# Hybrid mLSTM and latent-attention trunk on one core: a low part and two high parts issued earlier at the start of the second mixer

## The chip, the cores and the metric

One core of one Trainium2 chip runs the whole program. The metric is the device time of one execution in microseconds (us); lower is better.

## The reference, cut to what matters

Two residual layers on x of 256 tokens by 2048 float32 values, each a token mixer followed by a top-2 mixture of 16 experts. The change lies between the experts of layer 0 and the first heads of layer 1's mixer, multi-head latent attention (MLA).

```python
def mla_mixer(xn, w_in, kv_norm, w_ukv, q_norm, k_norm, w_out):
    ...
    p = xn @ w_in
    q = p[..., :H * dqk].reshape(bsz, s, H, dqk)
    ckv = p[..., H * dqk:H * dqk + MLA_KV_RANK]
    k_rope = p[..., H * dqk + MLA_KV_RANK:]
    kv = (rmsnorm(ckv, kv_norm) @ w_ukv).reshape(bsz, s, H, MLA_NOPE + MLA_DV)
    ...
    k = jnp.concatenate([k_nope, jnp.broadcast_to(k_rope[:, :, None, :], (bsz, s, H, MLA_ROPE))], axis=-1)
    q = rmsnorm(q, q_norm)
    k = rmsnorm(k, k_norm)
    ...

def reference(x, ...):
    for i in range(DEPTH):
        ...
        x = x + y
        x = x + moe_ffn(rmsnorm(x, norm_ffn[i]), router_w, router_b, moe_w_gate[i], moe_w_up[i], moe_w_down[i])
    return x
```

## The kernel before, in words

Every engine has its own hand-written instruction stream; semaphores are the only order between them.

**Weight units.** The weights of the mixers' projections come in units of 512 rows by 512 columns (384 columns for a query pair), each loaded by the SP queue into one of eight ring buffers. A float32 product is made of three passes of matmuls in a reduced format: a high part of the weights with the high part of the tokens (XTH), the high part of the weights with the low part of the tokens (XTL), and the low part of the weights with XTH. `high(s)` on ScalarE copies ring unit s to one of two buffers HI (line 1234); it waits until the unit has landed and until TensorE has used unit s - 2, which had the same buffer. `low(s)` on VectorE subtracts HI from the ring unit in place, giving LO (line 1595); it waits for `high(s)`. `token_unit` on TensorE (line 690) runs the three passes of a unit: for each, four row groups by two token tiles, that is eight matmuls. In the first four units of the second mixer the pass with LO comes before the pass with XTL.

**Names of units.** S_CKV to S_CKV + 3 are the compressed kv's units (512 columns). S_PAIRS + 5i to S_PAIRS + 5i + 3 are the query units of head pair i, S_PAIRS + 5i + 4 is its kv unit, which multiplies the compressed key (CKH and CKL, its high and low part) with its up-projection.

**The end of layer 0's experts.** The last pair's outputs are scattered back to the tokens in four blocks of 512 columns. VectorE adds each block to X (`add_block`, two instructions, line 1926). As blocks are ready, TensorE turns them (`turn_final`, eight transposes, line 662), VectorE multiplies the turned tiles by the norm's gain (`final_turned`, line 1605), ScalarE copies them to XTH (`final_high`, line 1393) and GpSimd subtracts to get XTL (line 629, two instructions per block). `squares` on ScalarE (line 1369) sums squares of each finished block. After the four kv units TensorE multiplies the rope key's columns (lines 667 to 669), then query units 0 and 1.

**The rope key and the compressed key.** ScalarE copies the compressed kv out of PSUM (line 1466) and VectorE norms it. Behind query unit 1, TensorE turns the rope key (line 1166, which counts `krope_done` to 2) and the compressed kv (line 1172, eight transposes). ScalarE copies the turned rope key (line 1474). VectorE multiplies the turned compressed key by its gain (line 2075), ScalarE copies it to CKH (line 1479), VectorE subtracts to get CKL (line 2079). The kv unit of head pair 0 waits for CKL and for the rope copies.

**Layer 1's experts.** Their loads use the ring buffers and others as they come free. The SP queue issues each when TensorE has used the unit that was there, counted by `unit_used`, or when the attention output's low parts are made (`ot_ready`).

Of the kernel before, what the change touches and what calls it, by code (L numbers as in the profile page):

```python
# [152 lines left out]
S_CKV = U_MOE0  # L153
S_PAIRS = S_CKV + 4
# [18 lines left out]
def pair_turn(l, i):  # L173

    return LAYER_PAIRS * l + i + (OVER_PAIRS if i >= MIDDLE else 0)
# [28 lines left out]
def trunk(nc, w, out):  # L204
# [8 lines left out]
    with ctx:  # L213
# [5 lines left out]
        def sem(name):  # L219
            if name not in sems:  # L220
                sems[name] = ctx.enter_context(nc.semaphore(name))
            return sems[name]
# [172 lines left out]
        def vec4(at):  # L395
            return VEC[:, at:at + 4].unsqueeze(2).broadcast_to([P, 4, P])

        def ps4(bank):
            return PS[:, bank, :].rearrange("p (a b) -> p a b", a=4)

        def unit_arrived(eng, u):

            eng.wait_ge(sem(f"unit_loaded_{PLACE[u]}"), 16 * TURN[u])
# [34 lines left out]
        def stream(s):  # L438

            return s if s < S_CKV else s - S_CKV + U_CKV  # L440

        def width(s):

            return PAIR_Q if S_PAIRS <= s < S_BOUT and (s - S_PAIRS) % 5 < 4 else UNIT_C
# [773 lines left out]
        def _(act):  # L1218
# [9 lines left out]
            def high(s):  # L1228

                u, n = stream(s), width(s)  # L1230
                unit_arrived(act, u)
                if s >= 2:
                    act.wait_ge(sem("unit_used"), stream(s - 2) + 1)
                act.activation(HI[s % 2][:, :, 0:n], ring[PLACE[u]][:, :, 0:n], ACT.Copy).then_inc(sem("hi_ready"), 1)  # L1234
# [234 lines left out]
            act.activation(KRX, PS[0:ROPE, 0, 0:SEQ], ACT.Copy).then_inc(sem("krope_copied"), 1)  # L1469
            act.wait_ge(sem("ckv_means"), 1)  # L1470
            act.activation(SSQ[:, 4:6], SSQ[:, 2:4], ACT.Sqrt).then_inc(sem("ckv_roots"), 1)
            act.wait_ge(sem("krope_done"), 2)
            for t in range(NT):
                last = act.activation(b_["KR"][:, t, :], PS[:, 0, t * ROPE:(t + 1) * ROPE], ACT.Copy, scale=RST[:, t:t + 1])
            last.then_inc(sem("krope_copied"), 1)
            high(S_PAIRS + 2)
            for t in range(NT):
                act.wait_ge(sem("ckt_tmp"), t + 1)
                act.activation(CKH[:, :, t * P:(t + 1) * P], b_["T"][:, t, :].rearrange("p (a b) -> p a b", a=4), ACT.Copy)\
# [2 lines left out]
            def q_copy(i):  # L1482
                act.wait_ge(sem("unit_used"), U_PAIRS + 5 * i + 4)
                if i:
                    act.wait_ge(sem("qk_normed"), 2 * i)
                for t in range(NT):
                    act.activation(b_["QP"][:, t, :], PS[:, 6 + t, 0:PAIR_Q], ACT.Copy,
                                   scale=RST[:, t:t + 1]).then_inc(sem("q_read"), 1)

            def kv_copy(i):  # L1490
                act.wait_ge(sem("unit_used"), U_PAIRS + 5 * i + 5)
                for t in range(NT):
                    act.activation(b_["KVP"][:, 2 * (i % 2) + t, :], PS[:, 4 + t, :], ACT.Copy).then_inc(sem("kv_read"), 1)

            def roots(i):
                act.wait_ge(sem("qk_means"), i + 1)
                act.activation(b_["RT"], b_["SS"], ACT.Sqrt).then_inc(sem("qk_roots"), 1)

            def heads_copy(i):
                for p in range(2):  # L1500
                    act.wait_ge(sem("nope_turned"), 2 * i + p + 1)
                    act.activation(QKN[p], PS[:, 2 * p, :], ACT.Copy).then_inc(sem("nope_ready"), 1)
                act.wait_ge(sem("rope_turned"), i + 1)
                act.activation(QKR, PS[:, 1, :], ACT.Copy).then_inc(sem("rope_ready"), 1)

            def exps(i):
                for p in range(2):
                    act.wait_ge(sem("max_ready"), 2 * i + p + 1)
                    for t in range(NT):
                        act.activation(PR[p][:, t, :], PS[:, 2 * p + t, 0:SEQ], ACT.Exp,  # L1510
                                       bias=SM[:, p, t:t + 1], accum_out=SM[:, p, 2 + t:3 + t]).then_inc(sem("exp_done"), 1)

            def probs_copy(i):
                for p in range(2):
                    act.wait_ge(sem("probs_turned"), 2 * i + p + 1)
                    act.activation(PT[p], PS[:, 2 * p, :].rearrange("p (a b) -> p a b", a=2), ACT.Copy)\
                        .then_inc(sem("pt_ready"), 1)

            def o_copy(i):
                for p in range(2):  # L1520
                    h = 2 * i + p
                    act.wait_ge(sem("o_done"), h + 1)
                    act.activation(b_["OT"][:, h, :], PS[:, 2 * p, 0:SEQ], ACT.Copy).then_inc(sem("o_copied"), 1)

            def out_high(g):
                act.wait_ge(sem("o_copied"), 4 * g + 4)
                act.activation(XTH[:, 4 * g:4 * g + 4, :], b_["OT"][:, 4 * g:4 * g + 4, :], ACT.Copy).then_inc(sem("ot_hi"), 1)

            for i in range(N_PAIR):
                s = S_PAIRS + 5 * i  # L1530
                if i:
                    high(s + 1)
                    kv_copy(i - 1)
                    high(s + 2)
                    if i >= 2:
                        probs_copy(i - 2)
                    roots(i - 1)
                high(s + 3)
                if i >= 2:
                    o_copy(i - 2)  # L1540
                high(s + 4)
                if i:
                    heads_copy(i - 1)
                high(s + 5)
                q_copy(i)
                if i == N_PAIR - 1:
                    for g in range(3):
                        out_high(g)
                if i:
                    exps(i - 1)  # L1550
# [29 lines left out]
        def _(dve):  # L1580
# [10 lines left out]
            def low(s):  # L1591

                u, n = stream(s), width(s)
                dve.wait_ge(sem("hi_ready"), s + 1)
                tt(LO[PLACE[u]][:, :, 0:n], ring[PLACE[u]][:, :, 0:n], HI[s % 2][:, :, 0:n], ALU.subtract)\  # L1595
                    .then_inc(sem("lo_ready"), 1)

            def final_turned(g):

                for t in range(NT):  # L1600
                    n = 2 * g + t
                    dve.wait_ge(sem("turned"), 8 + n + 1)
                    if n >= 4:
                        dve.wait_ge(sem("xt_ready"), 8 + n - 3)
                    tt(b_["T4"][:, n % 4, :].rearrange("p (a b) -> p a b", a=4), ps4(N2_BANKS[g] + t),
                       vec4(V_MIX + 16 + 4 * g), ALU.mult).then_inc(sem("xt_tmp"), 1)
# [296 lines left out]
            def experts(l):  # L1903
# [17 lines left out]
                def add_block(m, j, d, counted):  # L1921
                    for t in range(NT):
                        dve.wait_ge(sem(m + "scattered"), 8 * j + 2 * d + t + 1)
                        xs = X[:, t, d * UNIT_C:(d + 1) * UNIT_C]
                        bank = FINAL_BANKS[d] + t if counted == "x_final" else 2 + t
                        tt(xs, PS[:, bank, :], xs, ALU.add).then_inc(sem(counted), 1)  # L1926
# [84 lines left out]
                for d in range(1, 4):  # L2011
                    add_block(m, pair_turn(l, PAIRS - 1), d, "x_final")
                    if l == 0 and d == 1:
                        final_turned(0)
                    if l == 0 and d == 2:
                        low(S_CKV)
                        final_turned(1)
                if l == 0:
                    low(S_CKV + 1)
# [17 lines left out]
            rooted(0, SSQ[:, 6:8], 0)  # L2037
            route(0)
            experts(0)


# [117 lines left out]
            for i in range(N_PAIR):  # L2159
                s = S_PAIRS + 5 * i  # L2160
# [42 lines left out]
            rooted(2, SSQ[:, 6:8], 1)  # L2203
            route(1)
            experts(1)


# [41 lines left out]
```

## Time and profile before

| What | us |
|---|---|
| median of three runs | 1727.77 |
| lowest and highest run | 1727.18, 1729.4 |
| the profiled execution | 1728.72 |
| its span | 1727.1 |

| Engine | busy, us | share of the span |
|---|---|---|
| TensorE, matmuls | 1681.7 | 97% |
| TensorE, weight loads | 1077.2 | 62% |
| VectorE | 757.1 | 44% |
| ScalarE | 493.0 | 29% |
| GpSimd | 51.7 | 3% |

Times of the profile count from the start of the span. Layer 0's experts end at 896 us; the second mixer runs from there, and layer 1's experts to the end of the span. A row of a timeline gives the start, the length, the engine (PE is TensorE's matmuls, PEld its weight loads, ACT is ScalarE, DVE is VectorE, POOL is GpSimd, SPq the SP queue), the line, the operation with output and inputs, and how many instructions are merged; in brackets stands how long the engine sat idle before, and what ended that. Ends of matmuls are modelled and overlap the next start.

### The profile page before, as it was taken

The page shows a single profiled execution, that of the slowest core. Times are in us where ns is not written, and L with a number is a line of the kernel's source. Part 1 is how long each engine was busy: PE and PEld are TensorE (multiplying, and loading weights), DVE is VectorE, ACT ScalarE, POOL GpSimd, SP SyncE. Part 2 cuts the span into 40 slices and gives each one's busy share as a digit, 9 for nine tenths or more (in the row PEclk, how much of TensorE's full clock was granted, in tenths as well). Part 3 has the DMA queues.
Part 4 walks back from the last instruction along what each step waited for, and adds up shares of the span by engine and source line. Part 5 has one row for each costly group of instructions (what it writes and reads, how often), then busy time and mean ns, then how long its engine had stood idle before and what let it go on. Part 6 is the DMA issues. An engine that isn't in the chain of part 4 may idle for free.

```text
span 1727.1 us, 20986 instructions
## 1 busy us (share of the span) xinstructions
PE 1681.7 (97%) x8790; PEld 1077.2 (62%) x8790; DVE 757.1 (44%) x1278; ACT 493.0 (29%) x649; POOL 51.7 (3%) x32
## 2 busy tenths in 40 slices
PE   6999999999999999999999999999999999999998
PEld 6998777787444434443358999988754444444343
DVE  5775478754222222222246777775522222221222
ACT  5435455643200000000034566564330000000000
POOL 2000000000000000000022000010000000000000
PEclk9999999999999999999999999999999999999999
DMA  9655543356999999999994544454699999999997
GB/s 308 220 181 170 180 137 122 124 199 260 398 398 424 427 428 427 428 427 426 428 375 154 160 145 141 165 171 146 233 406 397 425 427 427 428 427 429 426 427 294
DMA packets 108728, 531.70 MB, mean 308 GB/s; under 512 B 12485, under 2 KB 29401, under 8 KB 77657
## 3 DMA queue, kind: packets, MB, share of 16 engines
q1 hardware_dynamic: 108256, 530.17, 78.0%
q8 instruction: 73, 1.20, 0.3%
q14 instruction: 23, 0.18, 0.0%
q10 hardware_dynamic: 344, 0.13, 0.0%
q0 software_dynamic: 32, 0.02, 0.0%
HBM read 528.20 MB, written 2.10 MB: 307 GB/s over the span
## 4 chain that ended last, share of the span: by engine, by line
PE 87%; DMA 8%; DVE 2%; ACT 1%; issue 0%; ACTq 0%; SPq 0%; DVEq 0%
PE PS L690 31%; PE PS L988 20%; PE PS L1020 13%; PE PS L950 7%; PE PS L784 5%; DMA DOUBLE<-in_moe_w_down 3%; DMA DOUBLE<-in_moe_w_up 3%; PE PS L963 2%; DMA WIDED<-in_moe_w_up 2%; PE PS L964 1%; PE PS L869 1%; PE PS L1153 1%; PE PS L1127 1%; PE PS L1132 0%; DVE LO L1595 0%
## 5 line engine op out<-in xcount | busy, mean ns | idle before, releaser
L988 PE MATMUL PS<-DOUBLE,AREA 128*64 128x512 f32 x1312 | 361.0, 598 | 5.4 <-DMA DOUBLE<-in_moe_w_up 5.4
L1595 DVE TENSOR_TENSOR LO<-ring,HI 128x2048 fp32r<-128x2048 f32 (+1 forms) x124 | 267.4, 2157 | 178.4 <-ACT HI L1234 178.1
L1234 ACT ACTIVATE HI<-ring 128x2048 fp32r<-128x2048 f32 (+1 forms) x124 | 223.6, 1804 | 270.5 <-PE PS L690 224.8
L988 PE MATMUL PS<-OVD,AREA 128*64 128x512 f32 x480 | 219.6, 603 | 8.7 <-issue 5.0
L1926 DVE TENSOR_TENSOR X<-PS,X 128x512 f32<-128x512 f32 x128 | 82.2, 685 | 317.6 <-PE PS L964 317.6
L988 PEld LDWEIGHTS PS<-DOUBLE,AREA 128*64 128x64 f32 x1312 | 110.4, 137 | 153.5 <-issue 153.0
L1020 PE MATMUL PS<-DOUBLE,AREA 128*64 128x512 f32 x640 | 170.0, 595 | 1.3 <-DMA DOUBLE<-in_moe_w_down 0.5
L690 PE MATMUL PS<-HI,XTH 128*128 128x512 f32 (+1 forms) x672 | 159.7, 379 | 1.8 <-ACT HI L1234 1.5
L690 PE MATMUL PS<-LO,XTH 128*128 128x512 f32 (+1 forms) x672 | 152.8, 369 | 0.8 <-DVE LO L1595 0.8
L690 PE MATMUL PS<-HI,XTL 128*128 128x512 f32 (+1 forms) x672 | 152.5, 368 | 0.0
L988 PEld LDWEIGHTS PS<-OVD,AREA 128*64 128x64 f32 x480 | 63.4, 138 | 134.0 <-issue 134.0
L950 PEld LDWEIGHTS PS<-AREA,XN 128*128 128x128 f32 x1024 | 118.3, 194 | 26.0 <-issue 24.3
L690 PEld LDWEIGHTS PS<-LO,XTH 128*128 128x128 f32 x672 | 122.8, 188 | 17.4 <-DVE LO L1595 1.3
L690 PEld LDWEIGHTS PS<-HI,XTL 128*128 128x128 f32 x672 | 122.9, 188 | 16.4
L690 PEld LDWEIGHTS PS<-HI,XTH 128*128 128x128 f32 x672 | 120.9, 188 | 19.4 <-ACT HI L1234 2.1
L1935 DVE TENSOR_TENSOR AREA<-PS,VFF 128x512 f32<-128x512 f32 x64 | 44.3, 692 | 200.7 <-PE PS L950 200.7
L950 PE MATMUL PS<-AREA,XN 128*128 128x128 f32 x1024 | 124.4, 280 | 1.4 <-DVE AREA L1911 1.4
L1413 ACT ACTIVATE AREA<-PS 128x512 f32<-128x512 f32 x16 | 9.6, 597 | 395.7 <-PE PS L988 395.7
L988 PE MATMUL PS<-WIDED,AREA 128*64 128x512 f32 x256 | 115.6, 595 | 0.0
L1423 ACT ACTIVATE Y_hi<-PS,AREA 128x512 fp32r<-128x512 f32 x64 | 44.0, 687 | 250.1 <-PE PS L1020 250.1
L1020 PE MATMUL PS<-OVD,AREA 128*64 128x512 f32 x256 | 113.8, 595 | 1.0
L1020 PEld LDWEIGHTS PS<-DOUBLE,AREA 128*64 128x64 f32 x640 | 53.1, 137 | 65.9 <-issue 63.1
(296 smaller groups left out, 1789.6 us busy)
## 6 DMA issues: line engine op xcount, KB each, us to landing
DOUBLE<-in_moe_w_gate SPq DMA_DIRECT2D x40, 2048.0 KB, 21.8
DOUBLE<-in_moe_w_down SPq DMA_DIRECT2D x30, 2048.0 KB, 22.9
ring<-in_a_w_in SPq DMA_DIRECT2D x48, 1024.0 KB, 5.1
DOUBLE<-in_moe_w_up SPq DMA_DIRECT2D x24, 2048.0 KB, 22.0
WIDED<-in_moe_w_up SPq DMA_DIRECT2D x13, 2048.0 KB, 22.6
OVD<-in_moe_w_up SPq DMA_DIRECT2D x12, 2048.0 KB, 20.5
ring<-in_b_w_in SPq DMA_DIRECT2D x32, 768.0 KB, 4.3
OVD<-in_moe_w_down SPq DMA_DIRECT2D x11, 2048.0 KB, 18.0
```

What stands on the lines that cost most here:

```text
L690: mm = pe.matmul(PS[:, banks[t], 0:n], lhs(k0 + kk, t)[part], weights[:, kk, 0:n], start=first and kk == 0 and p == 0, stop=last and kk == ...
L784: last = pe.matmul(PS[:, 4 * (b % 2) + ch, 0:SEQ], weights[:, kk, ch * P:(ch + 1) * P], tokens[:, k, :], start=k == 0 and p == 0, stop=k = ...
L869: pe.matmul(PS[:, (5, 2)[j % 2], 0:DV_A + 1], a_["DT"][:, d, c * P:(c + 1) * P], VA[:, c, h, 0:DV_A + 1], start=True, stop=True).then_inc( ...
L950: last = pe.matmul(PS[:, bank, k * P:(k + 1) * P], XN[:, t, c * P:(c + 1) * P], m_["SEL"][:, t, :], start=(t == 0), stop=(t == NT - 1))
L963: pe.matmul(PS[:, bank, :], SCT[:, t * P:(t + 1) * P], YH[:, d, :], start=True, stop=False)
L988: last = pe.matmul(PS[64 * e:64 * e + 64, up, :], m_["XG"][:, c, 64 * e:64 * e + 64], slot(units[e])[:, kk, :], start=(c == 0), stop=(c == ...
L1020: last = pe.matmul(PS[64 * e:64 * e + 64, 4 + d, :], m_["AT"][:, c, 64 * e:64 * e + 64], slot(units[e])[:, d, :], start=(c == 0), stop=(c ...
L1234: act.activation(HI[s % 2][:, :, 0:n], ring[PLACE[u]][:, :, 0:n], ACT.Copy).then_inc(sem("hi_ready"), 1)
L1423: act.activation(YH[:, d, :], PS[:, 4 + d, :], ACT.Copy, scale=m_["GS"])\
L1595: tt(LO[PLACE[u]][:, :, 0:n], ring[PLACE[u]][:, :, 0:n], HI[s % 2][:, :, 0:n], ALU.subtract)\
L1926: tt(xs, PS[:, bank, :], xs, ALU.add).then_inc(sem(counted), 1)
L1935: tt(m_["XG"][:, 4 * g:4 * g + 4, :], ps4(2 + g % 2), VFF[:, l, 4 * g:4 * g + 4].unsqueeze(2).broadcast_to([P, 4, P]), ALU.mult)\
```

## The change

Three instructions' places in hand-written orders change; no instruction is added or removed.

- VectorE: `low(S_CKV)` moves from behind the additions of block 2 to in front of them, behind group 0's turned copies.
- ScalarE: `high(S_PAIRS + 2)` moves from behind the rope key's copies to in front of the wait for the rope key's turns.
- ScalarE: `high(S_PAIRS + 3)` moves from behind the compressed key's copies (it was the first instruction of the loop over head pairs) to in front of them. In the loop it stays for i > 0.

```diff
@@ -1469,11 +1469,12 @@
             act.activation(SSQ[:, 4:6], SSQ[:, 2:4], ACT.Sqrt).then_inc(sem("ckv_roots"), 1)
+            high(S_PAIRS + 2)
             act.wait_ge(sem("krope_done"), 2)
             for t in range(NT):
                 last = act.activation(b_["KR"][:, t, :], PS[:, 0, t * ROPE:(t + 1) * ROPE], ACT.Copy, scale=RST[:, t:t + 1])
             last.then_inc(sem("krope_copied"), 1)
-            high(S_PAIRS + 2)
+            high(S_PAIRS + 3)
             for t in range(NT):
                 act.wait_ge(sem("ckt_tmp"), t + 1)
@@ -1535,7 +1536,7 @@
                     roots(i - 1)
-                high(s + 3)
+                    high(s + 3)
                 if i >= 2:
                     o_copy(i - 2)
@@ -2012,8 +2013,8 @@
                     if l == 0 and d == 1:
                         final_turned(0)
+                        low(S_CKV)
                     if l == 0 and d == 2:
-                        low(S_CKV)
                         final_turned(1)
```

## Rows read from the trace of the kernel before

**Rows 1.** The page, the chain that ended last: its shares by engine.

```profile
PE 87%; DMA 8%; DVE 2%; ACT 1%; issue 0%; ACTq 0%; SPq 0%; DVEq 0%
```

**Rows 2.** Stretches. Columns: stretch; its length, busy time of each engine; PEclk, DMA share, GB/s.

```profile
1500.00:1600.00 100.00, 97.92 (x508) 44.47 (x506) 23.09 (x39) 5.14 (x8) 0.00 (x0) 1.00 1.01 428
1266.00:1268.00 2.00, 1.40 (x6) 1.40 (x7) 0.75 (x4) 2.00 (x3) 0.00 (x0) 0.65 1.01 422
1268.00:1270.00 2.00, 2.00 (x12) 2.00 (x11) 0.00 (x0) 2.00 (x3) 0.00 (x0) 0.50 1.04 422
```

**Rows 3.** Waits of TensorE, 890 to 975 us: in total, times, longest.

```profile
PE PS L690 <- ACT HI L1234: 1.5, 2, 1.0
PE PS L690 <- DVE LO L1595: 0.8, 1, 0.8
PE PS L1112 <- DVE XN L2144: 0.7, 1, 0.7
```

**Rows 4.** Timeline of TensorE's matmuls, the first kv unit. Columns: start us, length us, instruction.

```profile
896.88 2.06 PE L690 MATMUL PS<-HI,XTH 128*128 128x512 f32 x8 [0.23 <-ACT XTH L1393]
899.78 2.11 PE L690 MATMUL PS<-LO,XTH 128*128 128x512 f32 x8 [0.84 <-DVE LO L1595]
901.73 1.98 PE L690 MATMUL PS<-HI,XTL 128*128 128x512 f32 x8
```

**Rows 5.** Timeline of VectorE, 895 to 908 us.

```profile
895.76 1.28 DVE L1926 TENSOR_TENSOR X<-PS,X 128x512 f32<-128x512 f32 x2
896.96 2.77 DVE L1595 TENSOR_TENSOR LO<-ring,HI 128x2048 fp32r<-128x2048 f32 x1
899.65 1.28 DVE L1605 TENSOR_TENSOR AREA<-PS,VEC 128x512 f32<-128x512 f32 x2
...
905.89 2.29 DVE L1595 TENSOR_TENSOR LO<-ring,HI 128x2048 fp32r<-128x2048 f32 x1 [0.17 <-ACT HI L1234]
```

**Rows 6.** Timeline of GpSimd, single instructions between 896 and 907 us.

```profile
896.29 1.29 POOL L629 TENSOR_TENSOR XTL<-AREA,XTH 128x512 fp32r<-128x512 f32 x1 [534.46 <-ACT XTH L1393]
...
897.53 3.35 POOL L629 TENSOR_TENSOR XTL<-AREA,XTH 128x512 fp32r<-128x512 f32 x1
...
906.46 2.87 POOL L629 TENSOR_TENSOR XTL<-AREA,XTH 128x512 fp32r<-128x512 f32 x1 [0.78 <-ACT XTH L1393]
```

**Rows 7.** Timeline of ScalarE, the high part of the first kv unit.

```profile
892.57 1.90 ACT L1234 ACTIVATE HI<-ring 128x2048 fp32r<-128x2048 f32 x1
```

**Rows 8.** Timeline of TensorE, matmuls and weight loads, 935 to 948 us.

```profile
935.97 1.09 PE L1172 MATMUL PS<-CON,AREA 128*128 128x128 f32 x8
...
938.02 1.35 PEld L690 LDWEIGHTS PS<-HI,XTH 128*128 128x128 f32 x8 [1.19 <-ACT HI L1234]
938.02 1.68 PE L690 MATMUL PS<-HI,XTH 128*128 128x384 f32 x8 [0.96 <-ACT HI L1234]
...
939.54 1.55 PE L690 MATMUL PS<-HI,XTL 128*128 128x384 f32 x8
...
943.05 1.68 PE L690 MATMUL PS<-HI,XTH 128*128 128x384 f32 x8 [0.58 <-ACT HI L1234]
...
947.34 2.00 PE L690 MATMUL PS<-HI,CKH 128*128 128x512 f32 x8
```

**Rows 9.** Timeline of ScalarE, 936 to 949 us.

```profile
936.08 0.52 ACT L1474 ACTIVATE AREA<-PS,RST 128x64 f32<-128x64 f32 x2 [8.12 <-PE PS L1166]
936.48 1.48 ACT L1234 ACTIVATE HI<-ring 128x1536 fp32r<-128x1536 f32 x1
...
941.53 3.27 ACT L1234 ACTIVATE HI<-ring 128x1536 fp32r<-128x1536 f32 x2
947.60 1.49 ACT L1234 ACTIVATE HI<-ring 128x1536 fp32r<-128x1536 f32 x1 [2.80 <-PE PS L690]
```

**Rows 10.** Timeline of VectorE, the turned compressed key and its low part.

```profile
939.67 1.28 DVE L2075 TENSOR_TENSOR AREA<-PS,VEC 128x512 f32<-128x512 f32 x2
941.06 1.29 DVE L2079 TENSOR_TENSOR CKL<-AREA,CKH 128x512 fp32r<-128x512 f32 x2
```

## The prediction, made before the changed kernel was built

> **What bounds the kernel now.** I read the chain that ended last first: 87% of it is TensorE, 8% is transfers [rows 1]. So an edit on ScalarE and VectorE pays only where TensorE waits for them. Then the table by stage: in the experts the transfers are the limit (DMA share 1.01 from 1500 to 1600 us) [rows 2]. The change lies between the two expert layers, at the start of the second mixer, from 892 to 950 us. For that stretch I read the waits of TensorE: the whole list from 890 to 975 us has four entries, three of which are in [rows 3] (the fourth is the 0.23 us at 896.88 [rows 4]). Two of them belong to the change's two places: 0.8 us for a low part, and 1.5 us in two waits for high parts. The third, 0.7 us for VectorE at 966 us, comes later. Nothing else stops TensorE between 901.73 and 938 us, so whatever is won in the first place reaches the second. The idle numbers are made from modelled matmul ends, so I work from start to start instead.
>
> **Part 1, the low part of the first kv unit.** Before, the unit's first pass starts at 896.88, its low pass at 899.78, its third pass (the tokens' low parts, XTL) at 901.73 [rows 4]. VectorE does two additions of block 2 at 895.76, then the low part at 896.96, then the turned copies of group 1 at 899.65 [rows 5]. The edit swaps the additions and the low part. The high part it reads was begun at 892.57 and took 1.90 us, so it is there at 894.47, 1.29 us before VectorE comes to it [rows 7]: no new wait. It adds and removes no instruction; what it moves issues no DMA and passes no other queue.
> When would the low part end? At 896.96 it took 2.77 us, at 905.89 the same form took 2.29 [rows 5]. GpSimd explains the difference: its first XTL subtraction runs from 896.29 to 897.58, and the second, which alone would take the 1.29 us of the first, takes 3.35 and ends at 900.88, 1.2 us after the low part has ended [rows 6]. At 906.46 a GpSimd subtraction found VectorE's low part already running, and ended at 909.33, 1.15 us after the low part's end at 908.18 [rows 5, 6]. So the two run one after the other, and who starts first goes first. After the edit the low part starts at 895.76, half a microsecond ahead of GpSimd, takes 2.29 and ends at 898.05. GpSimd's first ends about 899.2 (898.05 + 1.15), its second about 900.5.
> TensorE: first pass from 896.88, some 1.90 us (the low pass after a stop took 901.73 - 899.78 = 1.95; one without a stop is about 0.13 shorter, 1.82, as the shorter passes of [rows 8] also show: 1.52 from 938.02 to 939.54 after a stop, and 1.39 for those that follow at once, (947.34 - 943.05 - 1.52) / 2), so the low pass starts at 898.8, and the third pass at 900.6, with XTL there at 900.5. Against 901.73 that is **1.1 us**. Bounds: if GpSimd's pair still ends at 900.88, the third pass starts near 901.0 and the gain is 0.75 at most, less 0.13 for the stop: 0.6. It can't be more than 1.13, since TensorE then has no gap left in this unit, and a loss would need the low part to end after 899.65, 1.6 us later than computed. I take 1.1, since the two GpSimd rows agree within 0.1 us on what follows a low part's end.
> The Trainium skill bears on this step ("SBUF — State Buffer", section "Who interferes with whom"): a VectorE instruction with two SBUF inputs and a GpSimd instruction that reads SBUF exclude each other for the whole instruction, and issue order decides who blocks. By that rule this edit has a price, as it lets VectorE take the port before GpSimd comes. The rows above agree with it (3.35 us instead of 1.29). By the rule part 1 gives 1.1 us, by two engines that merely slow each other to the same 4.6 us for the pair it gives 0.6.
> What is pushed back: the additions of block 2, from 895.76 to 898.0, 2.3 us. Their readers are TensorE's turning of group 2, which comes after the whole first unit (past 902), ScalarE's squares of block 2, which stand behind group 1's high copies, and the SP queue's wait for all eight additions; the fourth block's additions still end by about 901.7. What follows on VectorE, the turned copies of group 1, starts at 899.2 instead of 899.65, so ScalarE, GpSimd and the next units are not later. Cost 0. If that cover went, the cost would be at most those 2.3 us.
>
> **Part 2, the two high parts.** TensorE's eight turns of the compressed key begin at 935.97; then it wants query unit 2 (S_PAIRS + 2). It stops: its weight loads sat idle 1.19 us until the high part, and the unit starts at 938.02 [rows 8]. ScalarE shows why: it waits for the rope key's turns, copies at 936.08, and only then does the high part, 1.48 us from 936.48 [rows 9]. This high part needs only its data, for which nothing waited at 936.48 [rows 9] (in the SP queue's order its load stands right behind those of query units 0 and 1), and the buffer that query unit 0 leaves when unit 1 starts, about 931.5. Moved ahead of the wait it runs while ScalarE has nothing to do and ends near 933. TensorE then starts at 938.02 - 1.19 = 936.83, and the first pass is 0.13 shorter: 1.19 + 0.13 = 1.32 us.
> Next, unit 3. Before it started at 943.05 [rows 8], because its high part, begun at 941.53 [rows 9], stood behind the compressed key's copies. Unit 2 without further stops ends its issue at 938.02 + 1.52 + 2 x 1.39 = 942.32: 0.73 of true stop, and again 0.13 of restart. After the edit the high part follows the rope copies, from 936.5 to 938.0, and unit 3 would start at 936.83 + 3 x 1.39 = 941.0. Gain 0.73 + 0.13 = 0.86. Together **2.2 us**: the kv unit starts at 936.83 + 6 x 1.39 = 945.2 instead of 947.34 [rows 8].
> Who stands behind the new places? On ScalarE: the rope copies (its high part is done 3 us before they are released: 0), and the compressed key's copies, which now come after unit 3's high part. VectorE's products for them took place at 939.67 behind the low part of unit 2 [rows 10]; now that low part runs at 933, so the products start at 937.0, ScalarE copies from 938.0, and the low part of the key, whose two instructions took 1.29 us from 941.06 [rows 10], is done near 940. The kv unit wants it at 945.2, so 5 us of cover. Unit 3's low part then ends near 941.8, needed at 943.8. The kv unit's high part starts when unit 2 frees its buffer, at 941.2, ready at 942.7. Without the cover each microsecond past 945.2 would cost one. Lower bound of part 2: the printed idle alone, 1.5 us [rows 3]; upper bound 2.2, as both gaps are then closed.
>
> **What is late next.** From the kv unit on every high part starts when TensorE frees a buffer (the one at 947.60 [rows 9] does, and VectorE's work hangs on it), so the pattern repeats, shifted; the 0.7 us at 966 [rows 3] stays. The second layer's expert loads are released by the count of units used or by the copies behind them, so their stream starts as much earlier and a limit by transfer rate shifts with it. Nothing is absorbed if that holds.
>
> **The sum.** 1.1 + 2.2 = 3.3 us. Against the profiled execution's 1728.72 (its span 1727.1 and 1.6 around it) that is 1725.4; that execution lies 0.95 above the median of the runs, 1727.77, to which the forecast refers: **1724.5**, 0.19% less. A measurement of this kernel can tell about 0.2%, 3.46 us, from no change; the line lies at 1724.3, just below the forecast.
>
> **Rivals.**
> (a) *The port keeps part 1 small, and part 2 gives the printed idle only*: 0.6 + 1.5 = 2.1 us, 1725.7. For it: GpSimd's end at 900.5 is only 0.1 before its need. Against: the start-to-start times above.
> (b) *The gain is taken back in the experts.* The loads are saturated [rows 2]; if their stream does not start earlier, for instance because its first loads wait for one another, all 3.3 us become transfer waits: 1727.8. Against: the releases named above.
> (c) *The clock helps.* Behind the router's short stops the granted clock was 0.65 and 0.50 in the stretches from 1266 to 1270 us [rows 2], which is 1.2 GHz in part; 2 x 0.35 + 2 x 0.5 = 1.7 us are lost there. If the shift makes that fall away, 3.3 + 1.7 = 5.0: 1722.8.
> (d) *Slower.* The same fall lasts longer. At half clock each microsecond costs half of one, so 6.6 more microseconds at 1.2 GHz cancel the gain, and 13.5 more put it 0.2% above before; TensorE would have to stop much more at the router than now, where the clock is back to 1.00 by 1270. Time with 14 more: 1724.5 + 7 = 1731.5. Little speaks for it.
> (e) *It does not do what it says*: an unseen wait holds the moved high parts (data or buffer) till where they stood; then only part 1 works, 1.1 us, 1726.7. Against: ScalarE idles 8 us before 936 with the unit's data in the ring.
>
> **How the numbers follow.** Forecast 60%, (a) 15%, (b) 8%, (c) 8%, (d) 4%, (e) 5%. The likeliest case's own range is 1723.8 to 1725.2 (0.7 either way, as the three runs lie within 1727.18 and 1729.4). To leave out no more than two in ten I go from 1722.9, the edge of (c), to 1726.4, past (a); (b), (d) and half of (e) lie outside. Faster by over 0.2%: two fifths of the forecast's 60, all of (c), and a little of (a) for the spread of the runs: 0.36. Slower: (d) and a rest: 0.05. Same: 0.59.
>
> **What would show it.** In the changed kernel's trace: VectorE's low part starts near 895.8 and takes 2.3 us; GpSimd's first XTL subtraction takes near 2.9, its pair ends near 900.5; the third pass starts near 900.6. The high part of query unit 2 runs near 930.4 to 932, ScalarE's next follows the rope copies; TensorE's two waits for high parts are gone and the kv unit starts near 944.1 (947.34 - 3.3). The wait at VectorE remains. Wrong if GpSimd's pair ends past 901, if a new wait for CKL or a low part appears before the kv unit, or if the start of the second expert layer is 3.3 us earlier while the end is not.

## The result, and the profile after

Median of 22 runs 1726.32 us (1724.0 to 1728.94), the kernel before 1730.04 us in 22 runs beside them (1726.74 to 1732.82). Ratio 0.998, 95% interval 0.9974 to 0.9987: 3.7 us less by the medians, 2.2 to 4.5 by the interval. The interval does not hold 1, so the kernel is faster. The forecast had put 0.59 on no difference that can be told, which it took to be anything up to 0.2%, and 0.36 on faster by more than 0.2%. The measured difference, 0.2% with 0.13% to 0.26% as its interval, lies at that line; what the runs do tell is that there is a difference. The profiled execution took 1724.79 us, its span is the first line here (the page of the changed kernel; the second line is its chain by engine and answers to [rows 1]):

```profile
span 1723.1 us, 20986 instructions
...
PE 89%; DMA 7%; ACT 1%; DVE 1%; issue 1%; ACTq 0%; SPq 0%; DVEq 0%
```

The waits of TensorE from 890 to 965 us, the whole list, in the columns of [rows 3]. The two entries for high parts and the one for the low part are gone, nothing took their place:

```profile
PE PS L1112 <- DVE XN L2145: 0.7, 1, 0.7
PE PS L690 <- ACT XTH L1393: 0.2, 1, 0.2
```

The first unit on TensorE, against [rows 4]. The low pass no longer stops, the third pass starts at 900.58 instead of 901.73:

```profile
896.85 2.08 PE L690 MATMUL PS<-HI,XTH 128*128 128x512 f32 x8 [0.23 <-ACT XTH L1393]
898.76 1.98 PE L690 MATMUL PS<-LO,XTH 128*128 128x512 f32 x8
900.58 2.01 PE L690 MATMUL PS<-HI,XTL 128*128 128x512 f32 x8
```

VectorE and the first two subtractions of GpSimd, against [rows 5, 6] (two timelines of the changed kernel). The low part starts 0.53 us ahead of GpSimd and takes its undisturbed 2.28 us; GpSimd's first subtraction takes 2.91 instead of 1.29, and ends at 899.17, 1.16 us after the low part:

```profile
895.73 2.28 DVE L1596 TENSOR_TENSOR LO<-ring,HI 128x2048 fp32r<-128x2048 f32 x1
897.93 1.28 DVE L1927 TENSOR_TENSOR X<-PS,X 128x512 f32<-128x512 f32 x2
899.13 1.28 DVE L1606 TENSOR_TENSOR AREA<-PS,VEC 128x512 f32<-128x512 f32 x2
```

```profile
896.26 2.91 POOL L629 TENSOR_TENSOR XTL<-AREA,XTH 128x512 fp32r<-128x512 f32 x1 [534.67 <-ACT XTH L1393]
...
899.13 1.29 POOL L629 TENSOR_TENSOR XTL<-AREA,XTH 128x512 fp32r<-128x512 f32 x1
```

TensorE and ScalarE further on, against [rows 8, 9] (two timelines of the changed kernel). Unit 2's high part runs at 930.59, in the stretch in which ScalarE idled for 8 us in the kernel before; unit 3's runs right behind the rope copies. TensorE goes from the turns (934.85) to the kv unit (944.10) without a stop:

```profile
934.85 1.09 PE L1172 MATMUL PS<-CON,AREA 128*128 128x128 f32 x8
935.70 1.63 PE L690 MATMUL PS<-HI,XTH 128*128 128x384 f32 x8
...
939.94 1.55 PE L690 MATMUL PS<-HI,XTH 128*128 128x384 f32 x8
...
944.10 2.00 PE L690 MATMUL PS<-HI,CKH 128*128 128x512 f32 x8
```

```profile
930.59 1.49 ACT L1234 ACTIVATE HI<-ring 128x1536 fp32r<-128x1536 f32 x1 [3.75 <-PE PS L690]
934.96 0.52 ACT L1475 ACTIVATE AREA<-PS,RST 128x64 f32<-128x64 f32 x2 [2.88 <-PE PS L1166]
935.36 1.49 ACT L1234 ACTIVATE HI<-ring 128x1536 fp32r<-128x1536 f32 x1
936.74 1.20 ACT L1480 ACTIVATE CKH<-AREA 128x512 fp32r<-128x512 f32 x2
```

From the first unit's start to the kv unit's start it is 947.34 - 896.88 = 50.46 us before and 944.10 - 896.85 = 47.25 after: **3.21 us**. This stretch is the ruler for the experiments. The kernel before and the changed kernel were each profiled a second time (below), and it came out as 50.47 and 47.24, so it tells 0.02 us, where the times of single executions spread over 6 us.

### The profile page after: what moved, and what is told of

It is laid out like the page before. It is cut to its first block, busy times and chain, and to the rows that moved or that the text cites. A ratio compares the mean times of both kernels' runs of the same rounds, so it can differ in the third digit from the quotient of the medians.

```text
span 1723.1 us, 20986 instructions
## 1 busy us (share of the span) xinstructions
PE 1680.1 (98%) x8790; PEld 1076.4 (62%) x8790; DVE 756.5 (44%) x1278; ACT 493.3 (29%) x649; POOL 51.3 (3%) x32
## 4 chain that ended last, share of the span: by engine, by line
PE 89%; DMA 7%; ACT 1%; DVE 1%; issue 1%; ACTq 0%; SPq 0%; DVEq 0%
PE PS L690 31%; PE PS L988 22%; PE PS L1020 13%; PE PS L950 7%; PE PS L784 5%; DMA DOUBLE<-in_moe_w_up 3%; PE PS L963 2%; DMA WIDED<-in_moe_w_down 2%; DMA DOUBLE<-in_moe_w_down 2%; PE PS L964 1%; PE PS L869 1%; PE PS L1127 1%; PE PS L1153 1%; PE PS L1132 0%; ACT AREA L1415 0%
```

## The experiments

In all, the time is compared with runs of the kernel before on the same chip. "Stretch" is the ruler above.

| Kernel | stretch, us | against before | median, us | before beside it | ratio's interval |
|---|---|---|---|---|---|
| before | 50.46 | | 1730.04 | | |
| changed | 47.25 | -3.21 | 1726.32 | 1730.04 | 0.9974 to 0.9987 |
| low part only | 49.35 | -1.11 | 1727.13 | 1729.84 | 0.9973 to 0.9991 |
| both high parts only | 48.37 | -2.09 | 1727.10 | 1729.84 | 0.9971 to 0.9989 |
| unit 2's high part only | 48.39 | -2.07 | 1728.87 | 1729.84 | 0.9977 to 0.9995 |
| unit 3's high part only | 49.58 | -0.88 | 1728.62 | 1729.84 | 0.9978 to 0.9995 |
| changed, low part between the additions | 48.34 | -2.12 | 1726.31 | 1729.88 | 0.997 to 0.999 |
| changed, a third high part ahead | 51.56 | +1.10 | 1731.44 | 1729.88 | 0.9999 to 1.0017 |
| changed, again | 47.24 | -3.22 | 1726.34 | 1729.88 | 0.9969 to 0.9987 |
| changed, heads' norm earlier | 47.22 | -3.24 | 1726.78 | 1729.88 | 0.9976 to 0.9993 |
| before, again | 50.47 | +0.01 | 1730.05 | 1729.20 | 0.9992 to 1.001 |
| low part and unit 2's high part | 47.26 | -3.20 | 1726.64 | 1729.20 | 0.9974 to 0.9993 |
| changed, more filler at the router | 47.24 | -3.22 | 1726.98 | 1729.20 | 0.9981 to 0.9999 |

The interval belongs to a ratio estimated from the runs. It need not be the quotient of the two medians beside it: for unit 2's high part only the ratio is 0.9986, the quotient 0.9994.

**The low part alone.**

```diff
                         final_turned(0)
+                        low(S_CKV)
                     if l == 0 and d == 2:
-                        low(S_CKV)
                         final_turned(1)
```

> Only the low part of the first kv unit is moved; the two high parts stay where they were. My theory (VectorE's low part and GpSimd's subtractions exclude each other, and the low part now goes first): the third pass of the first unit starts at 900.6 instead of 901.7, the pair of subtractions takes about 4.25 us, everything behind it on TensorE is 1.1 us earlier, both waits for high parts stay (1.5 us together), the kv unit starts at 946.2. Time 1.1 us below the kernel before. Rival (the two engines only slow each other to 4.6 us for the pair): third pass near 901.0, kv unit near 946.7, time 0.6 us below.

The stretch is 1.11 us shorter, as the exclusion of the two engines gives, and not 0.6. The waits for the high parts stayed (1.6 us in the list). By time it won 2.7 us, and the interval (1.6 to 4.7 us) does not hold 1.1; the timeline up to the experts gives no cause for the rest.

**The two high parts alone.** The other two hunks of the change, without the one above.

> Only the two high parts are moved; the low part stays behind the additions of block 2. My theory: the wait of 0.8 us for the low part stays, both waits for high parts go, query unit 2 starts at 936.8, unit 3 at 941.0, the kv unit at 945.15 (2.2 us earlier than 947.34). Time 2.2 us below the kernel before. Rival (only the printed idle is won): kv unit at 945.8, 1.5 us below.

2.09 us, not 1.5; the first pass behind the turns takes 1.47 us and not 1.39, so 2.2 was 0.1 too high. 1.11 + 2.09 = 3.20: the two parts add up to the whole, 3.21.

**Unit 2's high part alone, unit 3's alone.**

```diff
+            high(S_PAIRS + 2)
             act.wait_ge(sem("krope_done"), 2)
...
             last.then_inc(sem("krope_copied"), 1)
-            high(S_PAIRS + 2)
```

```diff
             high(S_PAIRS + 2)
+            high(S_PAIRS + 3)
             for t in range(NT):
                 act.wait_ge(sem("ckt_tmp"), t + 1)
...
                     roots(i - 1)
-                high(s + 3)
+                    high(s + 3)
```

> Of the two high parts only that of query unit 2 is moved, in front of the wait for the rope key's turns; that of unit 3 stays behind the compressed key's copies. Theory A (the moves are worth what they are worth alone, and add up): unit 2 starts at 936.8, but unit 3 still has a stop of 0.9 us, the kv unit starts at 946.0, time 1.3 us below the kernel before. Theory B (the first move also frees VectorE, whose products for the compressed key stood behind unit 2's low part, so ScalarE's copies and unit 3's high part come 2.6 us earlier, and that high part is ready at 940.4, before TensorE asks at 941.0): no stop at unit 3, kv unit at 945.2, the whole 2.2 us. The move of unit 3's high part would then be worth nothing beside the first.

> Of the two high parts only that of query unit 3 is moved, in front of the compressed key's copies and right behind unit 2's high part, which stays behind the rope copies. Both theories: unit 2 still starts at 938.0, unit 3 without a stop at 942.3, the kv unit at 946.5, time 0.9 us below the kernel before. With theory A this and the first move alone (1.3) add up to 2.2; with theory B they are 0.9 and 2.2 and don't add up.

Theory B holds. 2.07 and 0.88 don't add up to 2.09: the first move alone gives nearly all. The timelines of ScalarE and VectorE show how. First the kernel before, unit 2's low part on VectorE and the key's copies on ScalarE:

```profile
938.00 1.76 DVE L1595 TENSOR_TENSOR LO<-ring,HI 128x1536 fp32r<-128x1536 f32 x1 [8.93 <-ACT HI L1234]
```

```profile
940.39 1.23 ACT L1479 ACTIVATE CKH<-AREA 128x512 fp32r<-128x512 f32 x2 [2.43 <-DVE AREA L2075]
```

Then the kernel with only unit 2's high part moved, unit 2's low part and the key's products on VectorE, and ScalarE:

```profile
934.39 1.76 DVE L1595 TENSOR_TENSOR LO<-ring,HI 128x1536 fp32r<-128x1536 f32 x1 [4.16 <-ACT HI L1234]
938.26 1.29 DVE L2075 TENSOR_TENSOR AREA<-PS,VEC 128x512 f32<-128x512 f32 x2 [2.11 <-PE PS L1172]
```

```profile
937.24 0.52 ACT L1475 ACTIVATE AREA<-PS,RST 128x64 f32<-128x64 f32 x2 [2.88 <-PE PS L1166]
938.99 1.23 ACT L1479 ACTIVATE CKH<-AREA 128x512 fp32r<-128x512 f32 x2 [1.23 <-DVE AREA L2075]
940.12 1.48 ACT L1234 ACTIVATE HI<-ring 128x1536 fp32r<-128x1536 f32 x1
```

The key's copies start 1.75 us after the rope copies (938.99 - 937.24); in the kernel before it was 4.31 us (940.39 less the 936.08 of [rows 9]). The reason is that unit 2's low part is done long before VectorE's products for the key, which now start as soon as TensorE's turns are there, where before they stood behind it (939.67 [rows 10]). Unit 3's high part, still in its old place, ends at 941.6, and TensorE starts unit 3 at 942.23 without a wait for it.

> The changed kernel without the move of query unit 3's high part, which stands behind the compressed key's copies as before. By theory B of the earlier runs that move is worth nothing beside the other: from the start of the first unit to the kv unit's start 47.25 us as in the changed kernel, time as the changed kernel, 3.2 us below before. If the second move is worth anything, the stretch is longer than 47.25.

The changed kernel without the move of unit 3's high part has a stretch of 47.26 against 47.25, and its time can't be told from the changed kernel's. That move is worth nothing beside the other.

**The low part 0.6 us later.** In the changed kernel, between the two additions of block 2:

```diff
                         tt(xs, PS[:, bank, :], xs, ALU.add).then_inc(sem(counted), 1)
+                        if l == 0 and counted == "x_final" and d == 2 and t == 0:
+                            low(S_CKV)
...
                         final_turned(0)
-                        low(S_CKV)
```

> The changed kernel, but the low part of the first kv unit stands between the two additions of block 2, 0.6 us later than in the changed kernel: VectorE comes to it at about 896.33, GpSimd's first subtraction starts at 896.26. Exclusion by order of issue: GpSimd goes first, the low part starts in earnest at about 897.5 and ends at 899.7, the second subtraction ends at about 900.9; the low pass of TensorE starts at 899.8 and the third pass at 901.7, as in the kernel before; 0.6 us of delay cost 1.1 us, and the kv unit starts at 945.2. Rival (both engines run side by side, each somewhat slower): the low part ends by 898.9, TensorE's low pass starts at 898.8 or 898.9 and at most 0.2 us are lost. If VectorE wins the race of 0.07 us after all, the low part takes 2.3 us and nothing is lost.

VectorE and GpSimd (two timelines of this kernel, which lies 1.9 us later than the changed one at this place):

```profile
897.65 0.68 DVE L1927 TENSOR_TENSOR X<-PS,X 128x512 f32<-128x512 f32 x1
898.25 3.37 DVE L1596 TENSOR_TENSOR LO<-ring,HI 128x2048 fp32r<-128x2048 f32 x1
901.54 0.68 DVE L1927 TENSOR_TENSOR X<-PS,X 128x512 f32<-128x512 f32 x1
```

```profile
898.18 1.29 POOL L629 TENSOR_TENSOR XTL<-AREA,XTH 128x512 fp32r<-128x512 f32 x1 [534.52 <-ACT XTH L1393]
```

GpSimd was first by 0.07 us and took its own 1.29 us; the low part took 3.37 us, 1.09 more than its own 2.28, about what was left of GpSimd's instruction. TensorE's wait of 0.8 us for the low part is back, and the stretch is 1.09 us longer than in the changed kernel (48.34 against 47.25): all of part 1 is lost to 0.6 us of delay. Side by side with some slowing would have cost 0.2 at most. The order of start decides. This rests on the timeline alone: the time of this kernel, 1726.31 us, can't be told from the changed kernel's 1726.34 beside it, as 1.1 us is less than so few runs can tell.

**A third high part ahead of the compressed key's copies.**

```diff
             high(S_PAIRS + 3)
+            high(S_PAIRS + 4)
             for t in range(NT):
                 act.wait_ge(sem("ckt_tmp"), t + 1)
...
-                high(s + 4)
+                if i:
+                    high(s + 4)
```

> The changed kernel with one more high part, the kv unit's, in front of the compressed key's copies. It waits until TensorE has used query unit 2 (940.0) and takes 1.9 us, so the copies begin at 942.0 instead of 936.7 and the compressed key's low part is done near 943.5. Theory of the prediction (the cover is what the kv unit leaves, 944.1): nothing is lost. Theory of VectorE's order: query unit 3's low part stands behind the key's low part on VectorE and would run from 943.5 to 945.3, while TensorE wants it at 942.7; TensorE stops 2.6 us in unit 3, the kv unit starts at 946.8, time 2.7 us above the changed kernel, 0.5 below the kernel before.

The stop is in unit 3's low pass, as VectorE's order gives, and not at the kv unit. TensorE's timeline of that kernel:

```profile
943.52 1.55 PE L690 MATMUL PS<-HI,XTL 128*128 128x384 f32 x8
947.87 2.93 PE L690 MATMUL PS<-LO,XTH 128*128 128x384 f32 x8 [2.80 <-DVE LO L1598]
950.60 1.62 PE L690 MATMUL PS<-HI,CKH 128*128 128x512 f32 x5
```

ScalarE's copies of the key, and on VectorE the key's low part with unit 3's low part behind it (merged with the kv unit's), in the same kernel:

```profile
944.21 1.13 ACT L1481 ACTIVATE CKH<-AREA 128x512 fp32r<-128x512 f32 x2
```

```profile
944.86 1.29 DVE L2082 TENSOR_TENSOR CKL<-AREA,CKH 128x512 fp32r<-128x512 f32 x2 [5.40 <-ACT CKH L1481]
946.07 3.95 DVE L1598 TENSOR_TENSOR LO<-ring,HI 128x1536 fp32r<-128x1536 f32 x2
```

The stretch from 948 to 950 us, in the columns of [rows 2] (the granted clock, third number from the end, is 0.50):

```profile
948.00:950.00 2.00, 2.00 (x7) 2.00 (x8) 2.00 (x2) 0.00 (x0) 0.00 (x0) 0.50 0.00 0
```

But the cost was 4.31 us (51.56 - 47.25), not 2.7. The true stop is 2.97 (from 943.52 + 1.38 = 944.90 to 947.87), and the pass behind it took 2.73 us from start to start instead of 1.39: the clock was at 1.2 GHz there. So within the ruler the stop cost its length, 0.13 of restart and 1.2 for the clock. The clock stayed at 0.50 until 951, and the kv unit's first pass took 2.14 us from start to start instead of 1.84, so a further 0.3 us lie behind the ruler's end. The median is 5.1 us above the changed kernel's (1731.44 against 1726.34).

**The changed kernel again.**

> The changed kernel once more, beside the others of this call. If the part of the difference beyond the 3.2 us (0.7 us in the profiled execution, won while TensorE waits for loads in the second layer's experts) is a matter of the single execution, the shift at the start of the second layer's experts is again 3.2 us and the rest differs from 0.7 us. If it belongs to the change, it is 0.6 to 0.8 us again.

I followed one point in each expert pair (the transposes of line 1002). The shift against the kernel before:

| | first kv unit's start | gathering, layer 1 | pair 5 of layer 1 | pair 6 | last pair |
|---|---|---|---|---|---|
| kernel before, us | 896.88 | 1266.60 | 1528.71 | 1586.34 | 1701.67 |
| changed | -0.03 | -3.22 | -3.44 | -3.67 | -3.92 |
| changed, again | -0.19 | -3.40 | -3.38 | -4.18 | -5.49 |
| before, again | -0.13 | -0.09 | -0.13 | -0.97 | -1.88 |
| low part only | +0.27 | -0.61 | -2.28 | -0.33 | -1.84 |
| high parts only | +2.04 | +0.17 | -1.44 | -2.17 | -3.42 |

Up to pair 5 of the second layer's experts the second profile of the changed kernel repeats the first within 0.2 us. Behind pair 5, where TensorE waits for loads, single executions drift apart, by up to 2 us from one pair to the next; the kernel before, profiled again (its run comes below), drifts by 1.9 us from itself by the last pair. The first kv unit's start lies anywhere from 896.69 to 899.12 in the twelve profiles in which nothing differs ahead of it. (The thirteenth, with more filler, adds work at the first router too and starts at 899.37.) The two kernels with a part of the change gain 1.6 to 1.7 us between the gathering and pair 5. That is the clock: in them the stretch at 1.2 GHz fell ahead of the gathering matmuls (last experiment). So the 0.7 us beyond 3.2 in the first profile belong to the single execution.

**The heads' norm earlier, for the second pair alone.**

```diff
+                    if i == 1:
+                        roots(0)
                     high(s + 2)
                     if i >= 2:
                         probs_copy(i - 2)
-                    roots(i - 1)
+                        roots(i - 1)
...
-                    low(s + 2)
+                    if i > 1:
+                        low(s + 2)
                     rn(i - 1)
                     nope(i - 1, 0)
+                    if i == 1:
+                        low(s + 2)
```

> The changed kernel, and for the second head pair alone the norm's roots ahead of query unit 7's high part on ScalarE, and unit 7's low part between the two halves of the heads' norm on VectorE. It aims at the wait of 0.7 us for VectorE near 963 us. VectorE would start the chain at 955.2 instead of 955.6 with the same work in it, so that it ends at 962.5 instead of 962.9: the turns of the heads start 0.35 us earlier, the wait is 0.3 us. Time 0.35 us below the changed kernel, which the time alone can't show. Rival: unit 7's low part comes too late for TensorE's pass at 960.7; it would have to end 1.8 us later than computed.

The wait for VectorE went from 0.7 to 0.4 us, where 0.3 was worked out. From the kv unit's start to the gathering (946.34 to 1265.32) it is 318.98 us, against 319.28 in the changed kernel (944.10 to 1263.38), so the 0.3 us reach the gathering. In time it can't be told from the changed kernel (1726.78 against 1726.34).

**The kernel before again.**

> The kernel before, unchanged, as one more entry beside its own runs. It shows what the comparison gives where there is no difference. If the entries are compared without a tilt, the ratio's interval holds 1 and the difference of the medians is under 1 us. If every entry comes out faster than the kernel before by something (the single moves measured 2.7, 1.0 and 1.2 us where their timelines show 1.1, 2.1 and 0.9), this one is 0.5 to 1.5 us faster as well.

Ratio 1.0001, from 0.9992 to 1.001. The comparison shows no tilt on this chip (the single moves were compared on another), and with 11 runs it tells about 1.6 us either way. That is too coarse to rank the single moves by time. The 1.6 us that the low part alone won beyond its timeline stay unexplained. Chance is one reading. Another is where the stretch at 1.2 GHz falls at the router (1.6 us if on the gathering, 0.2 if on the filler ahead of it, by the profiles of the next experiment). There is one profile of that kernel, and no run decides it.

**More filler at the router.**

```diff
-                keep_on(0, 512, 512, 512)
+                keep_on(0, 512, 512, 512, 512)
...
                     .then_inc(sem("counts"), 1)
+                keep_on(0, 256)
```

> The changed kernel with more filler matmuls on TensorE at both routers: a fourth of 512 columns ahead of the wait for the mask (0.94 us, as the three that took 2.82) and one of 256 columns behind the counts (0.5 us). They go where TensorE idles 0.96 and 0.84 us, just ahead of the stretch with the clock at 1.2 GHz that costs 1.6 us where it falls on the gathering matmuls. Theory 1 (these two stops bring the clock down): no stretch at 1.2 GHz behind the router, gathering in 3.84 us instead of 5.3 to 5.5, about 1.6 us per router won in those executions that had it. Theory 2 (the earlier stops, 0.3 to 0.8 us each ahead of the router, do it): the fall comes as before, now with more filler in it, and the time is the same or 0.5 us worse.

In its profile the clock at the second router, in layer 1, stayed at 1.00 and the gathering took 3.84 us. But so it did in the kernel with the earlier norm, which has no more filler (its stretch from 1264 to 1266, here), while the changed kernel had 0.50 there:

```profile
1264.00:1266.00 2.00, 1.16 (x11) 1.07 (x11) 1.37 (x7) 2.00 (x3) 0.00 (x0) 1.00 0.98 410
```

```profile
1264.00:1266.00 2.00, 2.00 (x11) 2.00 (x11) 0.00 (x0) 2.00 (x3) 0.00 (x0) 0.50 1.02 418
```

At the second router six of the thirteen profiles had the low stretch on the gathering, as in [rows 2] (before, before again, changed, changed again, unit 2's high part only, low part with unit 2's high part). Five had it on the filler ahead of it, where it costs 0.2 us (5.57 from the filler's start to the gathering's, for 5.34) and leaves the gathering at 3.84, and two had none.

The first router, in layer 0, says more, as the kernels but for the one with more filler run the same code up to there. All thirteen profiles had the low stretch: eleven on the filler, two on the gathering (5.47 us; unit 2's high part only, and unit 3's). So its place moves between executions of the same code. And the kernel with more filler had it as well:

```profile
439.00:442.00 3.00, 3.00 (x6) 1.45 (x6) 2.02 (x9) 2.99 (x7) 0.00 (x0) 0.50 1.05 442
```

Its filler starts at 438.98, so the clock was down before TensorE came to either of the two stops that the filler was to close. What TensorE did before were short pieces of work with stops of 0.35, 0.78 and 0.62 us between them. From the first of these pieces (line 713) to the gathering it took 10.54 us, against 9.66 to 9.68 in the ten others with the low stretch on the filler: the added filler cost 0.9 us there. So theory 1 fails as a full account, and the first router came out as theory 2 has it; that the earlier stops bring the clock down is not shown by an experiment that removes them. The time did not improve (1726.98), and the kernel with more filler is no better.

## Why the prediction was right in its sum and wrong in its verdict

- **Part 1, 1.1 us**: right. 1.11 by the undone half; low part 895.73 for 895.76 forecast, its end 898.01 for 898.05, GpSimd's pair ending at 900.42 for 900.5, third pass 900.58 for 900.6. The margin of 0.1 us between XTL and its use was real. That the two engines go one after the other was argued from three rows, and the kernel with the low part 0.6 us later shows it. The runs agree with the rule of the Trainium skill ("SBUF — State Buffer", "Who interferes with whom") that issue order decides who blocks, from both sides: 2.91 us for GpSimd where VectorE was first, 3.37 us for VectorE where GpSimd was.
- **Part 2, 2.2 us**: right in sum (2.09), wrong in its division. The prediction gave 1.32 us to the move of unit 2's high part, which gives 2.07 alone, and 0.86 us to the move of unit 3's, which is worth nothing beside the first (47.26 without, 47.25 with). The step overlooked that with unit 2's low part out of VectorE's way, the key's products and copies come early enough for unit 3's high part in its old place too. The prediction had worked out that VectorE's products would start at 937.0, and did not ask when unit 3's high part would run behind the copies after that.
- **The cover of 5 us for the compressed key's copies**: wrong. It was measured to the kv unit, which is not the first to feel it. Unit 3's low part stands behind the key's low part on VectorE and is wanted 1.4 us before the kv unit. Copies 5.3 us later (942.0 for 936.7 in the changed kernel's time) gave a stop of 3.0 us and cost 4.3. The prediction had the number (low part at 941.8, wanted at 943.8, 2 us) and named the larger one. In the changed kernel's trace unit 3's low part ends at 940.37 and its pass starts at 942.72, which is 2.35 us of cover; 5.3 less 2.35 is the stop.
- **Nothing absorbed in the experts**: seen up to pair 5 of layer 1 (-3.44 and -3.38 us in the two profiles of the changed kernel). Behind it the drift of single executions is of the size of the gain.
- **The sum, 3.3 us**: 3.21 on the timeline. The runs' 3.7 (2.2 to 4.5) hold it.
- **The step that failed is the last one, from the sum to the verdict.** It took 0.2%, 3.46 us, as what can be told from no change, with no row for it, and so called a computed gain of 3.3 us most likely none. The interval of 22 runs reaches 0.065% either way, 1.1 us, a third of the computed gain. With a mechanism worked out to 0.1 us, and no rival of weight on the other side, faster was the likeliest case.
- **The anchor.** The forecast time, 1724.5, was 1.8 us low. It stood on a median of three runs, 1727.77; 22 runs of the same kernel give 1730.04, 2.3 us more. The profiled execution's own level, 1728.72, less 3.3 would have given 1725.4. The measured 1726.32 still lay within the range, 0.1 us from its end.
- **Rivals.** (a) the port keeps part 1 small: excluded (1.11). (b) taken back in the experts: not seen in the time. (c) the clock: at the second router both profiles of the changed kernel had the stretch at 1.2 GHz on the gathering, as both of the kernel before, so the change did not make it fall away; its place does move between executions of the same code (first router). (d) slower by clock: not here; a fall of the clock that cost 1.5 us was seen at another place, behind the stop of 3.0 us that was put in. (e) does not do what it says: excluded.

## What to carry to other kernels

When several instructions of one queue are moved, work out the state after the first move before pricing the second: here one high part moved ahead of a wait freed another engine and made the second move worthless. Measure the cover of a delayed step to the first reader on any engine's queue behind it, not to the reader it was made for. And where a stretch of the timeline repeats to 0.02 us while whole runs spread over 6 us, judge small edits by that stretch, and anchor the level on more than three runs. Before you call a computed gain too small to tell, work out what the comparison tells: here 1.1 us with 22 runs a side, not 3.46.

## What the runs showed that I had not expected

- 0.6 us of delay on VectorE cost 1.09 us on TensorE, since GpSimd's instruction of 1.29 us slipped in ahead (0.07 us decided it).
- A stop of 3.0 us of TensorE was followed by 1.5 us of further loss at 1.2 GHz, 1.2 of it within the ruler. The stops of 1.19 and 0.73 us in the kernel before (1.0 and 0.6 as printed) had no such tail: their first passes were 0.13 us longer, nothing more.
- The start of the second mixer moves by up to 2.4 us between executions of the same code (896.69 to 899.12).
- All thirteen profiles had a stretch at 1.2 GHz at the first router, and eleven at the second.
